# Dilated attention taken tile by tile from the last, scores of two heads in turn on the row halves, and cross attention two steps deep

### Which function is being tuned?

```python
h = _rms_norm(x, norm_mix_pre[i])
z = h @ w_in_first                                   # q, k, v and the shifted parts
attn = _rms_norm(_dilated_attention(q, k, v), attn_out_gain[i])
rw = _rwkv7(r_r, k_r, v_r, xw, xa, xg, ...)
mixed = jnp.concatenate([attn, rw], axis=-1) @ w_out[i]
x = x + _rms_norm(mixed, norm_mix_post[i])
...
# second block
s = jnp.einsum("bthd,bmhd->bhtm", q, k) * XA_HEAD_DIM ** -0.5
p = jax.nn.softmax(s, axis=-1)
o = jnp.einsum("bhtm,bmhd->bthd", p, v).reshape(B, T, XA_DIM)
x = x + o @ wo
```

### Which lines change?

The dilated attention takes its items by tile, tile 3 (512 keys) first and tile 0 last, and writes the score products of two heads one after the other, instruction by instruction; the two heads lie in rows 0 to 63 and 64 to 127 of the same operands. As soon as the 8 heads of a tile are out, that tile's norm, turn and split run, a step at a time among the steps of the items, 8 steps apart. The output projection's first rows are opened in the order 3, 2, 1, 0, three of them ahead of the last item's end. The whole takes 42 steps after the two projections, where it took 47. The normalised rows go back into `heads1`, and the squares into idle places. In the cross attention the lag becomes 2, with three buffers for each kind of probabilities, and its output projection starts two steps later.

```diff
+def spaced(n, times, program):
+    for i in range(times):
+        if i:
+            yield from range(n - 1)
+        next(program)
+        yield
...
-        def attn_units(name, heads, keys, by_tile=False, lag=1, together=1):
+        def attn_units(name, heads, keys, by_tile=False, lag=1, together=1, last_first=False):
             items = [(h + i, t, keys(t)) for h in range(0, heads, together) for t in range(NT) for i in range(together)]
             if by_tile:
-                items.sort(key=lambda item: item[1])
+                items.sort(key=lambda item: -item[1] if last_first else item[1])
...
-        anormal, ascratch = zr[:, 0:2, :], zk[:, 0:2, :]
-        masked1 = two_of(anormal)
+        masked1 = two_of(zr[:, 0:2, :])
         probs1 = [spare1[:, i, :] for i in range(3)]
-        probst1 = two_of(ascratch) + [spare1[:, 3, :]]
+        probst1 = two_of(zk[:, 0:2, :]) + [spare1[:, 3, :]]
+        asquares = [vt[1][:, 1, :], vt[1][:, 0, :], vt[1][:, 1, :], zk[:, 0, :]]
...
-            yield from attn_units("dil", NHEAD, lambda t: (t + 1) * P, lag=2)
-            yield from rounds(TURN_ROUNDS, later(2, turn_units("attn1", NT, KH)))
+            yield from rounds(ATTN_STEPS, attn_units("dil", NHEAD, lambda t: (t + 1) * P, by_tile=True, lag=2, together=2, last_first=True),
+                              turn_dil_units(), out_dil_units())
...
+        def out_dil_units():
+            yield from range(ATTN_STEPS - 6)
             plan_rows("mix", 0, "out.0.0", "out.0.1", lambda t: (mix_out, 2 * t + 1), hold=True)
-            yield from range(NT)
+            yield from range(NT + 2)
-        TURN_ROUNDS = 7
+        OUT_ORDER = (3, 2, 1, 0)
+        HEADS_STEPS = NHEAD + 4
+        ATTN_STEPS = NHEAD * NT + 10
...
-        FILL_LAST = [0, 6, 3, 0, 3, 4, 1, 1, 1, 1, 1] + [1] * INVERT_PARTS + [2, 2, 2, 2, 2, 2, 2, 2, 2, 3, 3, 3, 3, 2, 2]
+        FILL_LAST = [0, 6, 3, 0, 3, 2, 1, 1, 1, 1, 1] + [1] * INVERT_PARTS + [2] * 14 + [3]
...
         def heads1_ready(eng, t):
-            eng.wait_ge(heads_out, attns["dil"]["base"] + len(attns["dil"]["items"]))
+            eng.wait_ge(heads_out, attns["dil"]["base"] + NHEAD * (t + 1))
-        def anormal_of(t):
-            return anormal[:, t % 2, :]
+        def heads_of(s):
+            return heads1[:, from_last(s), :]
+        def anormal_of(s):
+            return heads_of(s) if s < NT - 1 else zr[:, 0, :]
...
             def q(h, t):
-                if t == 0 and h in (0, 2):
-                    pe.wait_ge(qk_back[h // 2], 32 if h == 0 else 32 * (KH - 1))
+                if t == NT - 1 and h in (0, 4):
+                    pe.wait_ge(qk_back[h // 4], 64)
...
-            yield from pe_attn(pe, "dil", lambda h, t, n: [(q(h, t), kt[half(h % 2), h // 2, 0:n])], v, probs1, probst1)
-            yield from rounds(TURN_ROUNDS, later(2, pe_turn(pe, "attn1", anormal_of)))
-            columns_ready(pe, "attn1")
-            yield from pe_rows_open(pe, "out.0.0", "mix.0")
+            yield from rounds(ATTN_STEPS, pe_attn(pe, "dil", lambda h, t, n: [(q(h, t), kt[half(h % 2), h // 2, 0:n])], v, probs1, probst1),
+                              pe_turn_dil(pe), pe_out_dil(pe))
+        def pe_turn_dil(pe):
+            yield from range(HEADS_STEPS + 3)
+            yield from spaced(NHEAD, NT, pe_turn(pe, "attn1", anormal_of))
+        def pe_out_dil(pe):
+            yield from range(ATTN_STEPS - 6)
+            for s, t in enumerate(OUT_ORDER):
+                if s == NT - 1:
+                    yield from range(2)
+                pe.wait_ge(cols_lo, turns["attn1"]["split"] + s + 1)
+                pe_row(pe, "out.0.0", "mix.0", t, 0, True, order=OUT_ORDER)
+                yield
...
+        def act_norm_dil(act):
+            yield from range(HEADS_STEPS)
+            yield from spaced(NHEAD, NT, act_norm(act, "attn1", heads_of, heads1_ready, None, asums, squares=lambda s: asquares[s]))
...
+        def dve_norm_dil(dve):
+            yield from range(HEADS_STEPS + 1)
+            yield from spaced(NHEAD, NT, dve_norm(dve, "attn1", heads_of, asums, anormal_of, "attn_out_gain", buffers=NT))
...
-        probs4 = two_of(put("probs4", [P, 2, MEM]))
-        probst4 = two_of(put("probst4", [P, 2, MEM]))
+        probs4, probst4 = ([t[:, i, :] for i in range(3)] for t in (put("probs4", [P, 3, MEM]), put("probst4", [P, 3, MEM])))
...
-        XO_AFTER = XH + 2
+        XO_AFTER = XH + 4
...
-        in_turn(attn_units("xa", XH, lambda t: MEM, by_tile=True), cross_out_units(), router_units())
+        in_turn(attn_units("xa", XH, lambda t: MEM, by_tile=True, lag=2), cross_out_units(), router_units())
```

More of the change, by code:

```diff
@@ L563, in plan_rows, with pe_row @@
             slab_end[slab_no[last]] = banks.full_at(f"{unit}.{hf}/{NT - 1}")
-        def pe_row(pe, name, unit, t, k0, opens, acts=None):
+        def pe_row(pe, name, unit, t, k0, opens, acts=None, order=tuple(range(NT))):
             xh, xl = acts or (ahi, alo)
@@ L573, in pe_row @@
             pairs = [((xh[:, k0 + i, ts], xl[:, k0 + i, ts]), (wh[:, i, :], wl[:, i, :])) for i in range(k)]
-            if t == 0:
+            if t == order[0]:
                 ins = last_of(first_unit(pe, n, acc[:, :], pairs, False, opens, not opens))
@@ L579, in pe_row @@
                 banks.filled(ins, f"{unit}/{t}")
-            elif t == NT - 1:
+            elif t == order[-1]:
                 ins.then_inc(slab_used, 1)
@@ L684, in plan_turn, with act_norm @@
             in_turn(turn_units(*args, **how))
-        def act_norm(act, name, rows, ready, scratch, sums):
+        def act_norm(act, name, rows, ready, scratch, sums, squares=None):
             st = turns[name]
@@ L693, in act_norm @@
                     act.wait_ge(squares_made, n - 1)
-                nc.scalar.activation(scratch[:, t % 2, 0:st["depth"] * P], rows(t), ACT.Square,
-                                     accum_out=sums[:, t:t + 1]).then_inc(squares_made, 1)
+                to = squares(t) if squares else scratch[:, t % 2, 0:st["depth"] * P]
+                nc.scalar.activation(to, rows(t), ACT.Square, accum_out=sums[:, t:t + 1]).then_inc(squares_made, 1)
                 act.wait_ge(squares_made, n + 1)
@@ L739, in four, with act_split @@
             return bank[:, :].rearrange("p (j n) -> p j n", j=4)
-        def act_split(act, name, hi):
+        def act_split(act, name, hi, place=int):
             st = turns[name]
@@ L745, in act_split, with dve_split @@
                     acc = banks.take(act, f"{name}/{t}.{h}")
-                    nc.scalar.activation(hi[:, 4 * h:4 * h + 4, t * P:(t + 1) * P], four(acc), ACT.Copy).then_inc(cols_hi, 1)
+                    ts = slice(place(t) * P, (place(t) + 1) * P)
+                    nc.scalar.activation(hi[:, 4 * h:4 * h + 4, ts], four(acc), ACT.Copy).then_inc(cols_hi, 1)
                 yield
-        def dve_split(dve, name, hi, lo):
+        def dve_split(dve, name, hi, lo, place=int):
             st = turns[name]
@@ L754, in dve_split @@
                     dve.wait_ge(cols_hi, st["split"] + t * st["halves"] + h + 1)
-                    ks, ts = slice(4 * h, 4 * h + 4), slice(t * P, (t + 1) * P)
+                    ks, ts = slice(4 * h, 4 * h + 4), slice(place(t) * P, (place(t) + 1) * P)
                     nc.vector.tensor_tensor(lo[:, ks, ts], four(acc), hi[:, ks, ts].bitcast(F32), ALU.subtract).then_inc(cols_lo, 1)
@@ L1043, in fill_units_last, with turn_dil_units, from_last @@
                 yield from wide_units(n, 2, lambda j, s=s: (z_shifted, 11 + 2 * s + j), hold=True)
-            yield from attn_units("dil", NHEAD, lambda t: (t + 1) * P, lag=2)
-            yield from rounds(TURN_ROUNDS, later(2, turn_units("attn1", NT, KH)))
-            plan_rows("mix", 0, "out.0.0", "out.0.1", lambda t: (mix_out, 2 * t + 1), hold=True)
-            yield from range(NT)
-        TURN_ROUNDS = 7
+            yield from rounds(ATTN_STEPS, attn_units("dil", NHEAD, lambda t: (t + 1) * P, by_tile=True, lag=2, together=2, last_first=True),
+                              turn_dil_units(), out_dil_units())
+        def turn_dil_units():
+            yield from range(HEADS_STEPS + 3)
+            yield from spaced(NHEAD, NT, turn_units("attn1", NT, KH))
+        def out_dil_units():
+            yield from range(ATTN_STEPS - 6)
+            plan_rows("mix", 0, "out.0.0", "out.0.1", lambda t: (mix_out, 2 * t + 1), hold=True)
+            yield from range(NT + 2)
+        OUT_ORDER = (3, 2, 1, 0)
+        HEADS_STEPS = NHEAD + 4
+        ATTN_STEPS = NHEAD * NT + 10
+        def from_last(s):
+            return NT - 1 - s
         AFTER_PREP = 4
@@ L1437, in act_fill_last, with act_after_prep, act_split_dil @@
                 yield
[L1438 to L1446, removed]
+            yield from rounds(ATTN_STEPS, act_attn(act, "dil", masked1, peaks1, esum1, probs1, probst1), act_after_prep(act),
```

(34 more changed lines are left out.)

### What did one profiled run look like?

One profiled execution on the slowest core, in us unless ns is written; L12 is line 12 of the kernel. 1 busy time (PEld: TensorE's weight loads), 2 busy tenths in 40 slices (PEclk: granted clock), 3 DMA queues, 4 the chain that ended last, 5 costly groups with the idle time before them and its releaser, 6 DMA issues.

```text
span 1507.5 us, 19569 instructions
## 1 busy us (share of the span) xinstructions
PE 1414.9 (94%) x7826; PEld 1130.5 (75%) x7826; DVE 734.3 (49%) x1176; ACT 612.4 (41%) x960; POOL 474.3 (31%) x172
## 2 busy tenths in 40 slices
PE   6999998898989999999998999999999988699996
PEld 5777876587778888888887888777888867567762
DVE  3255367633364532516124498346254145666664
ACT  4444255323353422323225234744435444266552
POOL 2452113000326654636434374431244610200002
PEclk9999999557899999999999999999999998799998
DMA  6232113000235445454443333211332603889964
GB/s 218 84 126 71 65 57 112 2 1 1 81 119 158 161 129 164 127 165 128 159 134 104 106 99 111 84 57 57 108 105 95 227 1 151 330 335 422 416 258 182
DMA packets 98814, 207.60 MB, mean 138 GB/s; under 512 B 6784, under 2 KB 56320, under 8 KB 92064
## 3 DMA queue, kind: packets, MB, share of 16 engines
q1 hardware_dynamic: 91808, 181.13, 34.9%
q10 hardware_dynamic: 4608, 16.78, 2.8%
q0 software_dynamic: 2304, 8.39, 1.5%
HBM read 170.63 MB, written 35.65 MB: 137 GB/s over the span
## 4 chain that ended last, share of the span: by engine, by line
PE 81%; DVE 6%; ACT 5%; issue 3%; DMA 2%; POOL 1%; SPq 0%; POOLq 0%; DVEq 0%; ACTq 0%
PE bank L517 21%; PE bank L499 13%; PE bank L501 13%; PE bank L500 12%; PE bank L2913 4%; PE bank L837 3%; PE bank L813 3%; PE bank L828 2%; ACT whi L428 1%; PE bank L734 1%; PE bank L2850 1%; PE bank L1189 1%; PE bank L1296 1%; PE bank L1311 1%; PE bank L1303 1%
## 5 line engine op out<-in xcount | busy, mean ns | idle before, releaser
L436 POOL TENSOR_TENSOR wlo<-raw,whi 128x2048 fp32r<-128x2048 f32 (+2 forms) x83 | 378.7, 4563 | 633.3 <-ACT whi L428 596.7
L428 ACT ACTIVATE whi<-raw 128x2048 fp32r<-128x2048 f32 (+1 forms) x84 | 159.2, 1895 | 265.0 <-PE bank L501 242.1
L2043 DVE TENSOR_TENSOR ffn_relu<-ffn_relu 128x512 f32<-128x512 f32 x32 | 97.7, 3053 | 102.2 <-ACT ffn_relu L2023 102.2
L517 PE MATMUL bank<-alo,whi 128*128 128x512 f32 x352 | 140.4, 399 | 1.5 <-DVE alo L756 1.5
L517 PE MATMUL bank<-ahi,whi 128*128 128x512 f32 x352 | 138.1, 392 | 0.0
L499 PE MATMUL bank<-alo,whi 128*128 128x512 f32 (+1 forms) x344 | 135.3, 393 | 0.0
L501 PE MATMUL bank<-ahi,wlo 128*128 128x512 f32 (+1 forms) x344 | 134.0, 390 | 0.0
L500 PE MATMUL bank<-ahi,whi 128*128 128x512 f32 (+1 forms) x344 | 133.9, 389 | 0.0
L517 PE MATMUL bank<-ahi,wlo 128*128 128x512 f32 x352 | 87.8, 391 | 0.0
L517 PEld LDWEIGHTS bank<-alo,whi 128*128 128x128 f32 x352 | 66.8, 190 | 18.1 <-DVE alo L756 1.9
L517 PEld LDWEIGHTS bank<-ahi,whi 128*128 128x128 f32 x352 | 66.8, 190 | 14.5 <-issue 0.7
(11 more groups left out here) (527 smaller groups left out, 3009.6 us busy)
## 6 DMA issues: line engine op xcount, KB each, us to landing
raw<-in_w_in_dram SPq DMA_DIRECT2D x18, 1024.0 KB, 5.3
expert_gate_up<-in_expert_w_gate_dram SPq DMA_DIRECT2D x17, 1024.0 KB, 11.3
expert_gate_up<-in_expert_w_up_dram SPq DMA_DIRECT2D x17, 1024.0 KB, 14.8
expert_down<-in_expert_w_down_dram SPq DMA_DIRECT2D x17, 1024.0 KB, 9.6
raw<-in_w_ffn_up_dram SPq DMA_DIRECT2D x16, 1024.0 KB, 6.2
raw<-in_w_ffn_down_dram SPq DMA_DIRECT2D x16, 1024.0 KB, 5.6
raw<-in_w_in_first_dram SPq DMA_DIRECT2D x12, 1024.0 KB, 5.5
expert_rows_dram<-zero_rows SPq DMA_DIRECT2D x23, 512.0 KB, 6.9
```

The costliest lines, as they stand in the source:

```text
L428: nc.scalar.activation(whi[:, n % SPLIT, 0:k * c], raw[:, n % RAW, 0:k * c], ACT.Copy).then_inc(hi_made, 1)
L436: nc.gpsimd.tensor_tensor(wlo[:, n % SPLIT, 0:k * c], raw[:, n % RAW, 0:k * c], whi[:, n % SPLIT, 0:k * c].bitcast(F32), ALU.subtract).the ...
L517: ins = nc.tensor.matmul(acc, of, by, start=first and i == 0, stop=last and i == products - 1)
L2043: nc.vector.tensor_tensor(relu2[:, n % 2, :], relu[:, n % 2, :], relu[:, n % 2, :], ALU.mult).then_inc(up_sq, 1)
```

### How long did it take before?

| | us |
|---|---|
| median of 3 runs | 1517.64 (1510.94 to 1521.66) |
| the profiled execution, its own time | 1509.31 |
| its span in the profile | 1507.5 |
| TensorE busy | 1414.9 (94%) |
| VectorE busy | 734.3 (49%) |
| ScalarE busy | 612.4 (41%) |
| mean granted TensorE clock | 0.952 |

### What was predicted before the run?

TensorE was taken to bound the kernel where the change acts. Scores 13, tail 4 and cross attention 3 us made 20 off, 2 came back: 1517.6 - 18 = 1500 us, range 1482 to 1514.

### What happened to the run time?

New time over old: 0.9872, so faster.

The kernel takes 1498.7 us (median of 4 runs, 1493.49 to 1499.84) where the kernel before takes 1515.08 us (4 runs, 1510.94 to 1521.66) in the same comparison. The ratio is 0.9872, with a 95% interval of 0.9842 to 0.9903: 1.3% faster, 16 us by the medians and 19 by the ratio.

What follows compares the result with a forecast made beforehand.

Steps and rivals of the forecast that it cites:

- TensorE bounds the dilated attention, for a good part at the low clock: Dilated attention: TensorE busy nearly throughout, granted clock 0.54 from 300 to 360 us; its work there counts, nearly twice when low.
- the price of the new scores: Dilated scores on two row halves: 0.125 us an instruction, as the mixer's products, against 0.295, so about half the time.
- the allowance: Dilated scores: of 33.6 us covered time only about 27 counted, since some is overlap between the records.
- Scores 13 us off: Dilated attention: score products of two heads in turn on the row halves fall to about half, 13 us off.
- 2 us given back: Dilated attention: TensorE runs into ScalarE and VectorE sooner, and wide tiles meet the mixer's inversion; 2 us back.
- the net 11: Dilated scores: the 13 us off less the 2 us back.
- Tail 4 us off: After the last dilated item: TensorE idles 6.7 us; three of four tiles go beside the items, 4 us off.
- Cross attention 3 us off: Cross attention: two steps deep hides half of 7.4 us waiting for ScalarE's exponentials, less a longer tail; 3 us off.
- The clock as the way to a slower kernel: Dilated attention through tail: TensorE's clock falls earlier and stays low, ending at 1524 us; reverse, up to 30 us gain, about as likely.

### Why was the prediction right, and which terms were off?

**The main cause.** Two things make the kernel faster, and by the medians the larger is the row halves. With the scores of two heads issued in turn on the two row halves, and nothing else changed, the kernel took 1509.2 us against 1518.5, 9.4 us less. With the cross attention two steps deep, and nothing else, it took 1511.1 against 1518.5, 7.4 us less. The new order of the items alone made no difference that can be told (ratio 1.0015, 0.9995 to 1.0034). The new order with norms, turns and output rows among the items, but no row halves, took 1522.6 us, slightly slower than before; adding the row halves to it took 16.4 us off, to 1506.2. The whole dilated part (ratio 0.9914, 0.86% less) and the cross attention (0.49% less) together are close to the 1.3% measured. The prediction, 1500 us with a range of 1482 to 1514, met the measured 1498.7. The terms under it are another matter.

**TensorE bounds the dilated attention, for a good part at the low clock: right in the main.** Two heads' scores of 256 columns took 1.22 us where one head's had taken 1.22, both at the low level, and the scores' covered time fell from 34.7 to 18.8 us in the kernel with row halves alone. The Trainium skill ("TensorE: Matmul & The Clock Gate", Part 3 on packing small matmuls) says that products in different row groups run at the same time; the trace agrees. The prediction took the price of the new scores from the mixer's own products, which already lie on both halves (0.125 us an instruction against 0.295), and that was sound. It counted only 27 of the scores' 33.6 us, to allow for overlapping records; the 15.9 us that went away are near half of the full time, so the allowance was not needed. Where TensorE does not bound is the mixer's inversion: from 262 to 280 us of the kernel before VectorE is busy for 16.2 of the 18 us and TensorE for 11.9.

**Scores 13 us off, 2 us given back: both sizes too small, the give-back above all.** The kernel with row halves alone gained 9.4 us (5.9 to 12.8), and the net 11 lies within that. But 15.9 us of covered time went away, so some 6.5 us were given back and not 2. New waits of 13.3 us for VectorE's pass over the scores came, while others shrank. The prediction named VectorE and the mixer's inversion as the place, and blamed the wide tiles that come first. In fact the waits come with the old order of items as well (13.3 us) as with the wide tiles first (10.6), and none appears with the wide tiles first and one head at a time. By the code and the timeline they are waits for banks: two heads' scores fill two banks at once, and VectorE, with the mixer's masks (2.49 us at a time) or its inversion between two items, empties them one by one. Of the 13.3 us, 3.8 lie in the mask stages and 6.1 in the inversion, as predicted for the latter. That the banks are what makes them is argued; no run changed the banks or VectorE's order. The Trainium skill ("TensorEngine Tiling (Array Packing)", Gotcha 1: PSUM Pressure) warns that row tiling raises the pressure on the banks; the trace agrees, with 13.3 us where there was nothing.

**Tail 4 us off: not settled.** The step was that three of the four tiles' norms and turns go beside the items, so that TensorE's gaps behind the last item shrink. They did: beside row halves from 9.2 to 5.6 us, and the runs show some 4 us (ratio 0.9943 without the overlap, 0.9914 with it), but the intervals overlap, and TensorE's waits for k at the start fell as well, from 6.5 to 2.6 us. Without row halves the same step went the other way (ratio 1.0015 to 1.0038, some 3 us, again with intervals that overlap), though the gaps shrank from 7.5 to 5.2. The mean granted clock was 0.937 there against 0.943, which over 1520 us is 18 us more at the low level, worth at most some 9 us of work. Among the 17 runs of the kernel before, 0.001 less mean clock went with 0.6 us more, which for this difference would be about 4 us. Either is more than the gaps gave. That the low clock is what took it is argued from these means and not isolated.

**Cross attention 3 us off: the term that failed.** The step was that two steps deep would hide half of the 7.4 us of waits for the exponentials, less a longer tail. It took away 5.2 of the 7.4, all but the first wait, which has nothing ahead of it to hide behind, and the output projection's two later steps cost nothing that shows. The runs show 7.4 us, and their interval (3.8 to 11.2) leaves the 3 us out. In the traces the low clock was no part of it: its 3.4 us within the stretch only moved from behind the first wait to the end.

**The clock as the way to a slower kernel: not what came about.** The prediction held that shorter scores and more gaps could bring the low clock earlier and keep it through the tail. With row halves the mean granted clock rose instead, from 0.9435 to 0.950 alone and to 0.948 in the kernel after. At 0.950, time at the low level falls by about 20 us over the run; part of that is only the removed work's own time at that level. The mean clock was lower (0.937), and the kernel slower, with the new order and unshortened scores. Part of the fit of the total is luck: by the medians the whole dilated part took 12.3 us off where the prediction had 15, and the cross attention 7.4 where it had 3, and the two errors nearly cancel.

### What carries over to other kernels?

When two matmuls of 64 rows are put side by side, price the pair from a product of the same kernel that is already issued so, and then look at who empties the banks: here an engine that takes them one by one between longer jobs gave part of the gain back. A wait of each step for the other engine's result (scores, exponential, turn) was cheap to hide with one more step of lag: 5.2 of 7.4 us went. A window in which the clock no longer falls proves little; look over the whole stretch, for here the fall had only moved. Time each part of a compound change, alone and beside the others: the row halves were worth 9.4 us in the old order and 16.4 in the new one.

### What did the runs show of the hardware?

The moment at which TensorE's clock falls varies between kernels whose code in that stretch is the same. The kernel with the cross attention alone changed has the same dilated stretch as the kernel before, and yet fell to the low level near 257 us where the other fell near 270. The window from 262 to 280 us, first of the kernel before, then of that one:

```profile
262.00:280.00 18.00, 11.87 (x97) 8.32 (x99) 16.22 (x55) 6.35 (x16) 1.04 (x2) 0.73 0.00 1
```

```profile
262.00:280.00 18.00, 18.00 (x60) 12.97 (x60) 12.16 (x47) 4.50 (x13) 1.04 (x2) 0.50 0.01 1
```

The second does less in the same 18 us and looks fully busy; its stretch took 185.9 us against 178.1. It also came back up later, near 361 us against 355. A single pair of traces can be off by as much as a part of this change is worth. In windows of 3 us the granted clock reads 0.50 or 1.00 nearly throughout, which is 1.2 or 2.4 GHz; the Trainium skill ("TensorE: Matmul & The Clock Gate", Part 1) says that the gate has only these two settings, and the trace agrees.
